# Moving a row scaling from GpSimd to VectorE in a SwiGLU stage, and reordering the queues around it

## The chip, the cores and the metric

The kernel runs on one core of one Trainium2 chip. The time is the device time of one execution in microseconds. An execution is compared with another by its whole device time; the profile's span leaves out a little around it.

## What is computed

One layer of a hybrid encoder for 576 tokens (512 of a prompt and 64 of a sample). The part that matters here is the last one, the SwiGLU feed-forward with hidden width 2816, in fp32:

```python
hf = rms_norm(x, g_ffn)
x = x + (jax.nn.silu(hf @ w_gate) * (hf @ w_up)) @ w_down
```

and after it a final RMS norm. The kernel leaves the norm's factor r (one number for each token, the same in every row of the tile `rstd`, 128x576) out of the matmuls: it has g = (x g_ffn) @ w_gate and u = (x g_ffn) @ w_up without r, and needs silu(g r) * u * r. So every hidden tile of 128x576 is multiplied by `rstd` twice: g before the silu, and the product, or a factor of it, after.

## The kernel before

Tokens lie along the free dimension (576, as two halves of 288, `x_low` and `x_high`). The 2816 hidden columns are 22 tiles of 128. Tiles 0 and 1 are done in an early form; tiles 2 to 21 are twenty **windows** of TensorE, q = 0 to 19 (`NW` = 20, `G` = 19). Each product is split into high and low fp32r parts (three matmuls for one), and in each window the 2x2 blocks (gate and up by low and high tokens, over the halves of the contraction) are done with seven block products instead of eight, in Strassen's manner. These seven products are the **parts**, 12 matmuls of 288 columns each. TensorE's order in a window is part 2, 1, 4, 3, then part 0 of the next tile, then 5 and 6.

The other engines make the operands and take the results, each from a queue of its own in written order, held together by semaphores:

- ScalarE (`window`, lines 1714 to 1740; every activation has line 1311): the high part of each of the seven weight operands (`op_high(j, p)`, p is the next tile), the silu (`gate_silu`), and copies of accumulators out of PSUM (`first_copy`, `chain_copy(1)`, `chain_copy(2)`). Part 5 of TensorE waits for `chain_copy(2)`, which stands behind `op_high(2)` and `op_high(4)`; those wait for the weight sums of VectorE.
- VectorE (`window`, lines 2389 to 2402): `gate_high` (L2378 adds, L2380 multiplies g by `rstd`), `op_rest(6)` (L2339, low part of operand 6), `weight_sum_4` (L2324), `hidden` (L2386 and L2387, the two halves of silu times u), `gate_low` (L2368), `weight_sums` (L2332, L2334, L2335), `up_high` (L2374), `op_rest` 2, 4 and 3 (L2339).
- GpSimd (lines 2766 to 2781): `op_low` 0, 1 and 5 (L2731, low parts of three weight operands), and between them `hidden_scaled(n)` (L2763), the second multiplication by `rstd`, in place on a finished hidden tile. For the last two tiles VectorE does it (L2431).
- SyncE issues the weight loads, two tiles ahead.

After the windows come the twelve steps of the down projection, s = 0 to 11 (`LA` = 10, `LB` = 11), with the same seven parts and the hidden tiles as the moving operand. Its block sums of hidden tiles (`hidden_turn`), their high parts (`hidden_high`, ScalarE) and low parts (`hidden_low`, GpSimd and VectorE; L2756 and L2417) are put between the other work, for the first chunk during the last windows. `x1` to `x8` (L2461) add results of parts into the residual; part 3 of step s waits for `x3(s)`, which empties the bank that part 2 wrote. `D_VEC` lists VectorE's order in this stage and gives the semaphore values. In the last steps ScalarE squares the result, GpSimd adds the squares (`squares_added`) and TensorE sums them for the final norm.

`s_hsc` counts scaled tiles: `hidden_high`, `hidden_turn` and the squares wait for it where they reuse or read a whole chunk.

Of the kernel before, what the change touches and what calls it, by code (L numbers as in the profile page):

```python
# [106 lines left out]
def build(nc, i_, o_, cum_dram):  # L107
# [65 lines left out]
    c = rbase  # L173
# [83 lines left out]
    with ExitStack() as ctx:  # L257
# [77 lines left out]
        s_y, s_yst, s_xg = sem("s_y"), sem("s_yst"), sem("s_xg")  # L335
        s_hsc, s_yp, w_hid = sem("s_hsc"), sem("s_yp"), sem("w_hid")

# [57 lines left out]
        V_LOW = {2: V_LOW2, 4: V_LOW4, 3: V_LOW3}  # L395
        H_C12, H_SCALE, H_LOW, H_HIGH, H_N = 1, 2, 3, 4, 4
        W_POOL = {0: 1, 1: 2, 5: 3}
# [12 lines left out]
        for s in range(ND - 2):  # L410
            D_VEC += [(s - 1, "x7")] if s else []
            D_VEC += [(s, "low6")] if s else []
            D_VEC += [*(((s, "x3"), (s + 1, "s4")) if s == 0 else ((s + 1, "s4"), (s, "x3"))), (s + 1, "s2"), (s + 1, "s6"), (s + 1, "s3"), (s, "x2"), (s, "x5"),
                      (s, "x4"), (s + 1, "low2"), (s + 1, "x1"), (s + 1, "low4"), (s + 1, "low3"), (s, "x6")]
# [892 lines left out]
        def _(act):  # L1307
# [396 lines left out]
            def hidden_high(c, j):  # L1704

                if j in TURNS:
                    turns_made(act, c, TURNS[j])
                else:
                    act.wait_ge(s_hsc, (8, 16, 22)[c])
                if j in D_PLACE[c]:  # L1710
                    act.wait_ge(g_used, D_PLACE[c][j])
                activation(D_HI[c][j], D_SRC[c][j]).then_inc(h_hi[0], 1)

            def window(q):
                p = back(q, -1)
                last = only(q, G)
                op_high(6, q)
                if not only(q, 0):
                    gate_silu(back(q))
                chain_copy(1, q)  # L1720
                op_high(0, p)
                if last:
                    hidden_high(0, 1)
                op_high(1, p)
                op_high(2, p)
                op_high(4, p)
                chain_copy(2, q)
                op_high(3, p)
                if last:
                    hidden_high(0, 4)  # L1730
                    hidden_high(0, 3)
                    down_a21(1)
                else:
                    first_copy(p)
                    quarter_copy(back(q, -2))
                if only(q, G - 2):
                    hidden_high(0, 0)
                elif only(q, G - 1):
                    hidden_high(0, 2)
                op_high(5, p)  # L1740
# [45 lines left out]
            for s in range(LA):  # L1786
# [7 lines left out]
                for j in (0, 1, 2, 4, 3, 5):  # L1794
                    if j == 5:
                        down_a21(s + 2)
                        if s == LA - 1:
                            activation(small[0:96, S_LSD:S_LSD + 1], small[0:96, S_EPS:S_EPS + 1], ACT.Sqrt)
                    down_high(s + 1, j)
                    for made in HIGH_AT.get((s, j), ()):  # L1800
                        hidden_high(*made)
                if s == LA - 1:
                    down_high(LB, 0)

            down_high(LA, 6)
# [38 lines left out]
        def _(dve):  # L1844
# [461 lines left out]
            def early_hidden(t):  # L2306
                dve.wait_ge(g_used, 2 * t + 2)
                dve.wait_ge(s_silu, t + 1)
                v.tensor_tensor(halves(hidf[:, t, :]), two(2 * t + 1), halves(gt), ALU.mult).then_inc(s_hf, 1)
                dve.wait_ge(s_hf, t + 1)  # L2310
# [71 lines left out]
            def hidden(q):  # L2382
                reach(dve, s_silu, 3, 1, q)
                ff_done(dve, 5, q)
                t = q[0] + 2 if q[1] is None else 2 * q[1] + (q[0] + 2)
                v.tensor_tensor(hidf[:, t, x_low], ps[:, q[0] % 2, 0:HT], gt[:, x_low], ALU.mult).then_inc(w_hid, 1)  # L2386
                v.tensor_tensor(hidf[:, t, x_high], gt[:, x_high], ut[:, x_high], ALU.mult).then_inc(w_hid, 1)  # L2387
# [38 lines left out]
            window((G, None))  # L2426

            def hidden_scaled(t):
                dve.wait_ge(w_hid, hid_at(t))
                dve.wait_ge(s_hsc, t)  # L2430
                v.tensor_tensor(hidf[:, t, :], hidf[:, t, :], rstd[:, :], ALU.mult).then_inc(s_hsc, 1)  # L2431

# [56 lines left out]
            for s in range(LA):  # L2489
                if s:  # L2490
                    x7(s - 1)
                else:
                    gate_high((G, None))
                if s == 0:
                    x3(0)
                    down_sum_4(1)
                    hidden((G, None))
                    op_rest(6, (NW, None))
                else:
                    down_low(s, 6)  # L2500
                    down_sum_4(s + 1)
                    x3(s)
                down_sums(s + 1)
# [12 lines left out]
                elif s == 3:  # L2516
                    hidden_low(1, 6)
                elif s == 4:
                    hidden_scaled(20)
                    hidden_scaled(21)  # L2520
            x7(LA - 1)
# [48 lines left out]
        def _(pool):  # L2570
# [162 lines left out]
            def hidden_turn(c, j):  # L2733

                src = D_SRC[c]
                if j == 4:
                    pool.wait_ge(s_hsc, (8, 16, 22)[c])
                    a, b = quarter(hidf, c, 0, x_high), src[0]
# [18 lines left out]

            def hidden_scaled(t):
                if t < 2:
                    pool.wait_ge(s_hf, t + 1)  # L2760
                else:
                    pool.wait_ge(w_hid, hid_at(t))
                g.tensor_tensor(hidf[:, t, :], hidf[:, t, :], rstd[:, :], ALU.mult).then_inc(s_hsc, 1)  # L2763

            TURN_AT = {12: 4, 13: 3, 14: 2}
            for n in range(NW + 1):
                p = (n, None)
                if n == NW:
                    hidden_low(0, 2)
                op_low(0, p)  # L2770
                op_low(1, p)
                if n in TURN_AT:
                    hidden_turn(0, TURN_AT[n])
                elif n == G:
                    hidden_low(0, 0)
                if n < NW:
                    hidden_scaled(n)
                else:
                    hidden_low(0, 1)
                    hidden_low(0, 3)  # L2780
# [7 lines left out]
            def squares_added(m, cols, count, nth_):  # L2788
                after(pool, e_sq, count)
                if nth_ == 1:  # L2790
                    pool.wait_ge(s_hsc, 22)
                    other = hidf[:, 9, cols]
                else:
# [5 lines left out]
                       (2, 1): ((hidden_turn, 1, 5), (hidden_low, 1, 0)), (3, 1): ((hidden_low, 1, 2), (hidden_low, 1, 1)),  # L2799
                       (4, 0): ((hidden_low, 1, 5),), (5, 0): ((hidden_turn, 2, 4),),  # L2800
                       (5, 1): ((hidden_turn, 2, 3), (hidden_turn, 2, 2), (hidden_turn, 2, 5)),
# [12 lines left out]
            squares_added(0, whole, 1, 1)  # L2814
            squares_added(2, whole, 2, 2)
            down_rest(LB, 5)
            squares_added(3, whole, 2, 3)
            squares_added(4, x_low, 3, 4)
# [338 lines left out]
```

## Time and profile before

| | us |
|---|---|
| three runs | 806.45, 806.75, 806.97 (median 806.75) |
| the profiled execution, device time | 806.45 |
| its span | 804.7 |
| TensorE busy in the span | 783.2 (97%) |
| VectorE, ScalarE, GpSimd busy | 559.2, 454.5, 450.4 |

Busy time of TensorE counts overlapping matmuls once. In the timeline view a row is an instruction, or several alike in a row (xN): its start in the span, how long it took, engine, line, tiles written and read, and in brackets how long the engine had sat idle before it and which instruction ended that. The names are those of the program; a PSUM operand is `ps`, all other names are tiles in SBUF, but `p_s4` and its like, which are banks of `ps` too. Instructions of one engine overlap at their ends by about 0.08 us.

### The profile page before, as it was taken

The numbers are of one execution on the slowest core, as the hardware profiler recorded it, in microseconds if no ns is written. First come the engines' busy times: TensorE is split into PE (matmuls) and PEld (weight loads), VectorE is DVE, ScalarE is ACT, GpSimd is POOL, SyncE is SP. The second block draws the span as 40 slices with busy tenths as digits, with TensorE's granted clock in tenths as the row PEclk, the third lists the DMA queues.
The fourth block names the chain that finished last, engine by engine and source line by source line (L and its number), as shares of the span: only waits on it lengthen the run. The fifth ranks groups of instructions, "written<-read, shape, count | busy, mean of one in ns | idle before, by whom it ended". The sixth has DMA issues, their size and how long they took to land.

```text
span 804.7 us, 16014 instructions
## 1 busy us (share of the span) xinstructions
PE 783.2 (97%) x5739; PEld 744.6 (93%) x5739; DVE 559.2 (69%) x1050; ACT 454.5 (56%) x865; POOL 450.4 (56%) x327
## 2 busy tenths in 40 slices
PE   7999999999999999999999999999999998999995
PEld 6987998888888999998999999999999998999995
DVE  6354367887779736457589776766767688888784
ACT  7462565666677334554466555555555665556464
POOL 3665963383214555740465545445764488999945
PEclk9999999999999999999999999999999999999998
DMA  8342432111025333330123233322333122132213
GB/s 265 106 137 95 156 99 69 35 37 37 28 80 185 118 105 106 109 126 28 40 96 108 74 105 104 102 62 96 104 104 103 58 100 98 61 105 92 79 41 118
DMA packets 26506, 75.93 MB, mean 94 GB/s; under 512 B 2880, under 2 KB 7432, under 8 KB 26312
## 3 DMA queue, kind: packets, MB, share of 16 engines
q1 hardware_dynamic: 25888, 74.28, 28.6%
q8 instruction: 36, 0.59, 0.3%
q10 hardware_dynamic: 560, 0.88, 0.3%
q14 instruction: 22, 0.18, 0.1%
HBM read 68.62 MB, written 6.53 MB: 93 GB/s over the span
## 4 chain that ended last, share of the span: by engine, by line
PE 87%; DVE 4%; issue 3%; ACT 3%; POOL 2%; DMA 1%; SPq 0%; POOLq 0%; DVEq 0%; ACTq 0%
PE ps L1173 14%; PE ps L1174 13%; PE ps L1175 13%; PE ps L649 13%; PE ps L651 12%; PE ps L650 12%; PE ps L808 2%; PE ps L826 2%; PE ps L667 1%; PE ps L1078 1%; ACT whi L1311 1%; POOL wlo L2580 1%; DMA wraw<-w_front 1%; PE ps L675 1%; PE ps L791 1%
## 5 line engine op out<-in xcount | busy, mean ns | idle before, releaser
L1311 ACT ACTIVATE whi<-wraw 128x512 fp32r<-128x512 f32 (+3 forms) x150 | 112.8, 755 | 92.7 <-PE ps L1175 46.4
L649 PE MATMUL ps<-hhi,whi 128*128 128x288 f32 x480 | 144.3, 301 | 5.8 <-DVE hlo L1866 5.7
L2731 POOL TENSOR_TENSOR wlo<-wraw,whi 128x512 fp32r<-128x512 f32 x63 | 86.9, 1394 | 106.5 <-ACT whi L1311 106.5
L650 PE MATMUL ps<-hhi,wlo 128*128 128x288 f32 x480 | 142.7, 297 | 0.0
L651 PE MATMUL ps<-hlo,whi 128*128 128x288 f32 x480 | 142.6, 297 | 0.0
L2580 POOL TENSOR_TENSOR wlo<-wraw,whi 128x256 fp32r<-128x256 f32 (+2 forms) x83 | 89.7, 1108 | 83.9 <-ACT whi L1311 83.7
L1173 PE MATMUL ps<-hhi,whi 128*128 128x288 f32 x380 | 112.2, 295 | 2.1 <-ACT sqacc L1311 1.5
L1174 PE MATMUL ps<-hhi,wlo 128*128 128x288 f32 x380 | 111.9, 295 | 0.0
L649 PEld LDWEIGHTS ps<-hhi,whi 128*128 128x128 f32 x480 | 91.1, 190 | 7.5 <-DVE hlo L1866 5.6
L1175 PE MATMUL ps<-hlo,whi 128*128 128x288 f32 x320 | 94.4, 295 | 0.0
L650 PEld LDWEIGHTS ps<-hhi,wlo 128*128 128x128 f32 x480 | 90.9, 189 | 0.2
L651 PEld LDWEIGHTS ps<-hlo,whi 128*128 128x128 f32 x480 | 90.7, 189 | 0.0
L1173 PE MATMUL ps<-th,whi 128*128 128x288 f32 x281 | 83.1, 296 | 0.8 <-issue 0.8
L1174 PE MATMUL ps<-th,wlo 128*128 128x288 f32 x281 | 83.3, 296 | 0.0
L1175 PE MATMUL ps<-tl,whi 128*128 128x288 f32 x272 | 80.5, 296 | 0.0
L1173 PEld LDWEIGHTS ps<-hhi,whi 128*128 128x128 f32 x380 | 71.3, 188 | 2.7 <-issue 1.7
L1311 ACT ACTIVATE whi<-ps 128x512 fp32r<-128x512 f32 (+1 forms) x92 | 50.3, 583 | 38.4 <-DVE s L2334 28.0
L1174 PEld LDWEIGHTS ps<-hhi,wlo 128*128 128x128 f32 x380 | 71.4, 188 | 0.0
L1175 PEld LDWEIGHTS ps<-hlo,whi 128*128 128x128 f32 x320 | 60.0, 188 | 0.0
L1311 ACT ACTIVATE probs<-probs,small 128x128 f32<-128x128 f32 (+4 forms) x72 | 40.1, 557 | 32.8 <-DVE small L2027 32.5
L1173 PEld LDWEIGHTS ps<-th,whi 128*128 128x128 f32 x281 | 53.1, 189 | 1.0 <-issue 1.0
L2786 POOL TENSOR_TENSOR wlo<-wraw,whi 128x512 fp32r<-128x512 f32 (+1 forms) x33 | 44.1, 1345 | 17.6 <-ACT whi L1311 17.6
(372 smaller groups left out, 2253.9 us busy)
## 6 DMA issues: line engine op xcount, KB each, us to landing
wraw<-w_ff SPq DMA_DIRECT2D x44, 512.0 KB, 4.1
wraw<-w_front SPq DMA_DIRECT2D x41, 512.0 KB, 3.7
wraw<-w_down SPq DMA_DIRECT2D x16, 512.0 KB, 4.1
wraw<-w_down SPq DMA_DIRECT2D x8, 384.0 KB, 3.6
wraw<-w_front SPq DMA_DIRECT2D x7, 384.0 KB, 3.5
xa<-x_t SPq DMA_DIRECT2D x8, 288.0 KB, 5.1
xs<-x_t SPq DMA_DIRECT2D x7, 288.0 KB, 5.2
out_y<-xb SPq DMA_DIRECT2D x3, 576.0 KB, 3.1
```

The source lines that it names most:

```text
L649: nc.tensor.matmul(out, lh, rh, start=start, stop=False)
L650: nc.tensor.matmul(out, ll, rh, start=False, stop=False)
L651: return nc.tensor.matmul(out, lh, rl, start=False, stop=stop)
L808: mm = nc.tensor.transpose(ps[:, 2 + s % 2, 128 * kb:128 * kb + 128], probs[:, P_AT[u] + 128 * kb:P_AT[u] + 128 * kb + 128], ident[:, :])
L826: mm = nc.tensor.matmul(ps[64 * e:64 * e + 64, 4, 128 * kb:512], va[:, g, kb, h + e, :], pt[e][:, 512 * kb:512 * kb + 512 - 128 * kb], sta ...
L1173: nc.tensor.matmul(out, wh, xh, start=k == 0 and j in W_STARTS, stop=False, skip_group_check=True)
L1174: nc.tensor.matmul(out, wl, xh, start=False, stop=False, skip_group_check=True)
L1175: mm = nc.tensor.matmul(out, wh, xl, start=False, stop=k == kn - 1, skip_group_check=True)
L1311: return nc.scalar.activation(out, src, func, **kw)
L2580: mm = g.tensor_tensor(wlo[:, b % 3, c], wraw[:, b % 2, c], f(whi[:, b % 3, c]), ALU.subtract)
L2731: g.tensor_tensor(w_operand(1, j), src, f(w_operand(0, j)), ALU.subtract).then_inc(g_lo, 1)
L2786: g.tensor_tensor(down_operand(s, 1, j), src, f(down_operand(s, 0, j)), ALU.subtract).then_inc(g_lo, 1)
```

## The change

The second multiplication by `rstd` leaves GpSimd. VectorE does it on the gate: `gt` = silu(g r) is multiplied by `rstd` again, and the hidden tile is the product of that and u. Each `hidden` gets one more 128x576 instruction with a wait for its own result, and `hidden_scaled` (twenty on GpSimd, two on VectorE) and `s_hsc` are gone. In ScalarE's window `op_high(0)` goes ahead of the silu. On GpSimd, `op_low(0)` of n = 20 goes ahead of `hidden_low(0, 2)`. In step 0 of the down projection VectorE's `op_rest(6)`, the sum for step 1 and `hidden` come ahead of `x3(0)`. The load of the square root's table on ScalarE goes from before `down_high(LA, 5)` to behind `down_high(LB, 0)`, `squares_added(3)` goes ahead of `down_rest(LB, 5)` and `hidden_turn(2, 4)` half a step ahead.

```diff
-        H_C12, H_SCALE, H_LOW, H_HIGH, H_N = 1, 2, 3, 4, 4
+        H_C12, H_SCALE, H_AGAIN, H_LOW, H_HIGH, H_N = 1, 2, 3, 4, 5, 5
...
-            D_VEC += [*(((s, "x3"), (s + 1, "s4")) if s == 0 else ((s + 1, "s4"), (s, "x3"))), (s + 1, "s2"), (s + 1, "s6"), (s + 1, "s3"), (s, "x2"), (s, "x5"),
+            D_VEC += [(s + 1, "s4"), (s, "x3"), (s + 1, "s2"), (s + 1, "s6"), (s + 1, "s3"), (s, "x2"), (s, "x5"),
...
                 else:
-                    act.wait_ge(s_hsc, (8, 16, 22)[c])
+                    act.wait_ge(w_hid, hid_at((7, 15, 21)[c]))
...
                 op_high(6, q)
+                op_high(0, p)
                 if not only(q, 0):
                     gate_silu(back(q))
                 chain_copy(1, q)
-                op_high(0, p)
...
                     if j == 5:
                         down_a21(s + 2)
-                        if s == LA - 1:
-                            activation(small[0:96, S_LSD:S_LSD + 1], small[0:96, S_EPS:S_EPS + 1], ACT.Sqrt)
...
                 if s == LA - 1:
                     down_high(LB, 0)
+                    activation(small[0:96, S_LSD:S_LSD + 1], small[0:96, S_EPS:S_EPS + 1], ACT.Sqrt)
...
             def early_hidden(t):
                 dve.wait_ge(g_used, 2 * t + 2)
                 dve.wait_ge(s_silu, t + 1)
+                v.tensor_tensor(gt, gt, rstd[:, :], ALU.mult).then_inc(s_eg, 1)
+                dve.wait_ge(s_eg, t + 1)
...
             def hidden(q):
                 reach(dve, s_silu, 3, 1, q)
+                v.tensor_tensor(gt, gt, rstd[:, :], ALU.mult).then_inc(w_hid, 1)
                 ff_done(dve, 5, q)
+                reach(dve, w_hid, H_AGAIN, H_N, q)
...
-            def hidden_scaled(t):
-                dve.wait_ge(w_hid, hid_at(t))
-                dve.wait_ge(s_hsc, t)
-                v.tensor_tensor(hidf[:, t, :], hidf[:, t, :], rstd[:, :], ALU.mult).then_inc(s_hsc, 1)
...
                 else:
                     gate_high((G, None))
+                op_rest(6, (NW, None)) if s == 0 else down_low(s, 6)
+                down_sum_4(s + 1)
                 if s == 0:
-                    x3(0)
-                    down_sum_4(1)
                     hidden((G, None))
-                    op_rest(6, (NW, None))
-                else:
-                    down_low(s, 6)
-                    down_sum_4(s + 1)
-                    x3(s)
+                x3(s)
...
-                elif s == 4:
-                    hidden_scaled(20)
-                    hidden_scaled(21)
...
             for n in range(NW + 1):
                 p = (n, None)
+                op_low(0, p)
                 if n == NW:
                     hidden_low(0, 2)
-                op_low(0, p)
                 op_low(1, p)
...
-                if n < NW:
-                    hidden_scaled(n)
-                else:
+                elif n == NW:
                     hidden_low(0, 1)
                     hidden_low(0, 3)
                 op_low(5, p)
...
-                       (4, 0): ((hidden_low, 1, 5),), (5, 0): ((hidden_turn, 2, 4),),
+                       (4, 0): ((hidden_low, 1, 5),), (4, 1): ((hidden_turn, 2, 4),),
...
             squares_added(2, whole, 2, 2)
+            squares_added(3, whole, 2, 3)
             down_rest(LB, 5)
-            squares_added(3, whole, 2, 3)
```

## Rows read from the trace of the kernel before

**Rows 1.** The page's first lines: span and busy time of each engine.
```profile
span 804.7 us, 16014 instructions
...
PE 783.2 (97%) x5739; PEld 744.6 (93%) x5739; DVE 559.2 (69%) x1050; ACT 454.5 (56%) x865; POOL 450.4 (56%) x327
```

**Rows 2.** The timeline of VectorE in one window, from its start at 551.98.
```profile
551.98 0.46 DVE L2378 TENSOR_TENSOR tmp<-ps,sqacc 128x288 f32<-128x288 f32 x1 [2.00 <-PE ps L1175]
552.47 0.76 DVE L2380 TENSOR_TENSOR tmp<-tmp,rstd 128x576 f32<-128x576 f32 x1
553.15 0.69 DVE L2339 TENSOR_TENSOR wlo<-s,whi 128x512 fp32r<-128x512 f32 x1
...
554.35 0.45 DVE L2386 TENSOR_TENSOR hidf<-ps,tmp 128x288 f32 x1
554.71 0.45 DVE L2387 TENSOR_TENSOR hidf<-tmp 128x288 f32 x1
555.32 0.46 DVE L2368 TENSOR_TENSOR tmp<-ps,tmp 128x288 f32<-128x288 f32 x1 [0.16 <-DVE hidf L2387]
...
556.42 0.69 DVE L2334 TENSOR_TENSOR s<-wraw,ps 128x512 f32<-128x512 f32 x1
```

**Rows 3.** The timeline of ScalarE in the same window.
```profile
551.98 0.63 ACT L1311 ACTIVATE whi<-s 128x512 fp32r<-128x512 f32 x1 [0.97 <-PE ps L1175]
553.26 0.69 ACT L1311 ACTIVATE tmp<-tmp 128x576 f32<-128x576 f32 x1 [0.65 <-DVE tmp L2380]
...
555.16 0.64 ACT L1311 ACTIVATE whi<-wraw 128x512 fp32r<-128x512 f32 x1 [0.40 <-PE ps L1175]
...
561.54 0.63 ACT L1311 ACTIVATE whi<-wraw 128x512 fp32r<-128x512 f32 x1 [0.62 <-PE ps L1175]
```

**Rows 4.** The timeline of GpSimd in the same window.
```profile
554.84 1.49 POOL L2731 TENSOR_TENSOR wlo<-wraw,whi 128x512 fp32r<-128x512 f32 x1 [2.48 <-ACT whi L1311]
...
562.25 1.29 POOL L2731 TENSOR_TENSOR wlo<-wraw,whi 128x512 fp32r<-128x512 f32 x1 [3.29 <-ACT whi L1311]
```

**Rows 5.** All runs of GpSimd's line 2763: duration ns min/median/max, starts, shape.
```profile
L2763 POOL TENSOR_TENSOR hidf<-hidf,rstd x20: 1423/1444/1872, 435.7 to 649.5; 128x576 f32<-128x576 f32 x20
```

**Rows 6.** The timeline of TensorE in the same window: first matmul of part 5.
```profile
559.74 0.30 PE L1173 MATMUL ps<-hhi,whi 128*128 128x288 f32 x1
```

**Rows 7.** GpSimd and VectorE starting 0.04 us apart, timelines around 363.
```profile
363.03 0.73 POOL L2580 TENSOR_TENSOR wlo<-wraw,whi 128x256 fp32r<-128x256 f32 x1
...
363.07 1.30 DVE L2226 TENSOR_TENSOR mql<-mqf,mqh 128x576 fp32r<-128x576 f32 x1
```

**Rows 8.** Window 19, from 652.48: timelines of GpSimd, VectorE and TensorE.
```profile
653.33 3.19 POOL L2756 TENSOR_TENSOR pa<-paf,hlo 128x1152 fp32r<-128x1152 f32 x1
...
653.90 3.17 DVE L2339 TENSOR_TENSOR wlo<-s,whi 128x512 fp32r<-128x512 f32 x1
...
658.46 0.44 DVE L2368 TENSOR_TENSOR tmp<-ps,tmp 128x288 f32<-128x288 f32 x1
...
661.86 0.37 PE L1173 MATMUL ps<-hhi,whi 128*128 128x288 f32 x1 [1.46 <-ACT sqacc L1311]
```

**Rows 9.** Step 0 of the down projection: timelines of VectorE and of TensorE.
```profile
668.71 0.45 DVE L2461 TENSOR_TENSOR xb<-ps,xb 128x288 f32<-128x288 f32 x1
...
669.91 0.29 PE L1173 MATMUL ps<-hhi,whi 128*128 128x288 f32 x1
...
672.49 0.40 PE L1173 MATMUL ps<-pb,whi 128*128 128x288 f32 x1 [0.83 <-POOL wlo L2786]
...
677.78 0.37 PE L1173 MATMUL ps<-th,whi 128*128 128x288 f32 x1 [0.80 <-issue]
```

**Rows 10.** The last steps: timelines of ScalarE and of TensorE.
```profile
772.87 1.28 ACT L1311 ACT_TABLE_LOAD   x1
774.16 0.20 ACT L1311 ACTIVATE small<-small 96x1 f32<-96x1 f32 x1
...
780.95 0.37 PE L1173 MATMUL ps<-hhi,whi 128*128 128x288 f32 x1 [0.68 <-DVE xb L2461]
```

More of the change, by code:

```diff
@@ L335, in build @@
         s_y, s_yst, s_xg = sem("s_y"), sem("s_yst"), sem("s_xg")
-        s_hsc, s_yp, w_hid = sem("s_hsc"), sem("s_yp"), sem("w_hid")
+        s_eg, s_yp, w_hid = sem("s_eg"), sem("s_yp"), sem("w_hid")
         d_vec = s_lat, 4
@@ L2736, in hidden_turn @@
                 if j == 4:
-                    pool.wait_ge(s_hsc, (8, 16, 22)[c])
+                    pool.wait_ge(w_hid, hid_at((7, 15, 21)[c]))
+                    if c == 0:
+                        pool.wait_ge(s_hf, 2)
                     a, b = quarter(hidf, c, 0, x_high), src[0]
@@ L2756, in hidden_low @@
                 g.tensor_tensor(D_LO[c][j], D_SRC[c][j], f(D_HI[c][j]), ALU.subtract).then_inc(h_lopool[0], 1)
-            def hidden_scaled(t):
-                if t < 2:
-                    pool.wait_ge(s_hf, t + 1)
-                else:
-                    pool.wait_ge(w_hid, hid_at(t))
-                g.tensor_tensor(hidf[:, t, :], hidf[:, t, :], rstd[:, :], ALU.mult).then_inc(s_hsc, 1)
             TURN_AT = {12: 4, 13: 3, 14: 2}
@@ L2775, in _ @@
                     hidden_low(0, 0)
-                if n < NW:
-                    hidden_scaled(n)
-                else:
+                elif n == NW:
                     hidden_low(0, 1)
@@ L2790, in squares_added @@
                 if nth_ == 1:
-                    pool.wait_ge(s_hsc, 22)
+                    pool.wait_ge(w_hid, hid_at(21))
                     other = hidf[:, 9, cols]
```

## The prediction, made before the changed kernel was run

> **What bounds the kernel now.** Read the page's engine line first: TensorE is busy for 783.2 of 804.7 us [rows 1], so an edit on another engine moves the time only where it makes TensorE wait or ends a wait. Next, TensorE's own rows, looking for brackets: from the first window to the last but one there are none, and the windows follow each other every 11.2 us (19 steps of L2763 between 435.7 and 649.5 [rows 5]). The waits in and behind the windows are few: 1.46 us at part 5 of window 19 [rows 8], then three of about 0.8 at the end of step 0 of the down projection (0.83 the first, 0.80 the last) [rows 9], and one of 0.68 at 780.95 [rows 10]. Some 4.6 us in all is what this change could win at these places. Last, the timelines of VectorE, ScalarE and GpSimd in one window, to see how late each may get before TensorE notices.
>
> **What hides VectorE in a window.** Part 5 starts at 559.74 [rows 6] and waits for `chain_copy(2)`, behind two operand copies, behind `weight_sums`, behind `gate_low` (L2368, 555.32 [rows 2]). Window 19 shows this chain taut: `gate_low` at 658.46, part 5 at 661.86 with a wait in front [rows 8], 3.40 us later. So part 5 goes on time if `gate_low` starts by 559.74 - 3.40 = 556.34. It starts at 555.32, so the cover is 1.02 us. All that delays VectorE beyond that stops TensorE, in every window.
>
> **The port.** The added multiplication reads `gt` and `rstd`, both in SBUF. The rows show what such an instruction does beside GpSimd, whose instructions here all read two SBUF tiles. At 653.33 GpSimd started 1152 columns and VectorE's L2339 (`s` and `whi`, both SBUF) came at 653.90 and took 3.17 instead of 0.69 [rows 2, 8]: it ended at 657.07, 0.55 after GpSimd's end at 656.52. Seen from the other side: L2387 ran from 554.71 to 555.16, and GpSimd's L2731, started at 554.84, took 1.49 instead of 1.29 and ended 1.17 after it [rows 2, 4]. VectorE's instructions with a PSUM operand run through untouched beside GpSimd (L2334, 0.69 [rows 2]). Who starts first goes first, even by 0.04 us: GpSimd at 363.03, VectorE at 363.07 took 1.30 [rows 7]. So the blocked one ends, after the end of the other: on VectorE 0.69 - 0.14 = 0.55 for 512 columns, so 0.76 - 0.14 = 0.62 for 576 and 0.45 - 0.14 = 0.31 for 288; on GpSimd 1.17 for 512.
>
> The Trainium skill, page "SBUF — State Buffer", section "Who interferes with whom", states it as a rule: a VectorE instruction with two SBUF inputs contends with a GpSimd instruction that reads SBUF, and whichever issues first has the shared pair for the whole instruction. The trace agrees (3.17 for 0.69). Taken to the letter, the blocked one would start at the other's end and take its full time; each of the three blocks below would cost 0.12 to 0.14 more, some 0.4 us a window on top of the sum.
>
> **A window after the change,** step by step on the clock of the window shown:
> 1. ScalarE's `op_high(0)` now follows the copy of 551.98 (0.63) and starts a tenth before that ends and is over by about 553.13. The silu still waits for L2380 and keeps its 553.26 [rows 3]: this move costs ScalarE nothing, it fills its 0.65 of idle time.
> 2. GpSimd follows ScalarE by 0.08 (561.54 + 0.63, then 562.25 [rows 3, 4]), so `op_low(0)` comes at 553.21 and no longer at 554.84. VectorE's L2339 came at 553.15, 0.06 ahead, and has the port until its end at 553.84. GpSimd ends at 553.84 + 1.17 = 555.01.
> 3. The new multiplication comes where L2386 stood, at 554.35 (the silu is over at 553.95). GpSimd has the port; it ends at 555.01 + 0.62 = 555.63.
> 4. `hidden` waits for it: L2386 at 555.66 (0.03 from end to start, as between L2378 and L2380 [rows 2]), L2387 at 556.02. But ScalarE's next copy ends at 555.16 + 0.64 = 555.80 [rows 3], GpSimd starts `op_low(1)` at 555.88, 0.14 ahead of L2387, and runs to 557.17. L2387 ends at 557.17 + 0.31 = 557.48.
> 5. `gate_low` at 557.40, 2.08 late against a cover of 1.02. Part 5 at 557.40 + 3.40 = 560.80 instead of 559.74: 1.06, and the first matmul behind a wait takes 0.07 longer (0.37 for 0.30 [rows 8]). I take **1.1 us a window**.
>
> TensorE then goes on from part 5 into parts 6, 2 and 1, on which steps 1 to 5 hang, so the next window repeats this and nothing is made up. What is left of VectorE's lateness at the window's end goes into its idle time there, 2.00 us [rows 2]. Bounds: the multiplication's own time, 0.76 and 0.03 less the 0.16 of idle time at L2368 [rows 2], is 0.63, under the cover, so 0 below; above, with GpSimd's `op_low(0)` ahead of L2339 as well, 1.4 (the second rival). 18 windows (q = 1 to 18): **19.8**, from 0 to 25.6. Window 0 has no `hidden`, only the two early ones ahead of it that make VectorE late: between 0 and 1.1, I take 0.5.
>
> **What leaves GpSimd** is 20 times 1.44 us [rows 5]. It stands behind `op_low(1)` with nothing waiting for GpSimd in a window, so it gives nothing there.
>
> **Window 19 and step 0.** Here GpSimd's queue counts, and the chain has to be followed the same way; times from the window's start (652.48 before). `hidden_turn(0, 5)` on VectorE starts 1.4 before and `op_low(5)` of GpSimd gets the port behind it, to 1.1; L2380 to 1.7; `op_low(0)` to 2.9; L2339 to 3.4; `hidden_low(0, 2)`, 2.6 once it has the port (653.90 to 656.52 [rows 8]), to 5.9; the new multiplication to 6.6; `op_low(1)` to 7.7; L2387 to 8.0. `gate_low` at 7.95 stands against 5.98 before [rows 8]: 2.0 more of the wait at part 5. In step 0, `x3(0)` ran at 668.71, right behind L2380, in time for part 3 at 669.91 [rows 9]. Now it is behind `op_rest(6)`, a weight sum, the multiplication and `hidden`, with GpSimd's `op_low(5)` and `hidden_low(0, 3)` in the port between them: I get its end 23.1 after the window's start, and part 3 at 23.2, where it could have gone at 19.4. That is 3.8 of a new wait, but behind it the three waits of about 0.8 are gone, since GpSimd works on meanwhile. The last of them ended at 677.78, 25.3 after the start; the same matmul comes at 28.1. Together **2.8**, with bounds of -4.2 (all four waits gone: 1.46, 0.83, 0.8, 0.80 and four times 0.07) and 5.8 (2.0 and 3.8, with the old waits kept).
>
> **The last steps.** The table load of 1.28 at 772.87 [rows 10] and the root of 0.20 lie in idle time of ScalarE. Behind `down_high(LB, 0)` they push `down_high(LA, 6)` by about 1.1; VectorE's low part of it was itself blocked by GpSimd until 0.7 later, so 0.4 of it comes through to the wait at 780.95 [rows 10]. `squares_added(3)` ahead of `down_rest(LB, 5)` puts an addition of 576 columns, about 1.4 us like L2763's [rows 5], in front of a part that I estimate to have about 1 to spare: 0.3. Together **0.7**, between 0 and 2.5. The moved `hidden_turn(2, 4)` and VectorE's two scalings that go at 724 lie where TensorE doesn't wait: nothing.
>
> The page "ScalarE: Activation LUTs", section "What ACT_TABLE_LOAD costs", of the Trainium skill gives about 2.66 us for a load, 1.28 and a drain of 1.38. By it the last steps would cost 1.4 more. Here the root follows at 774.16, right behind the 1.28 [rows 10].
>
> **Sum** against the profiled execution, 806.45 (its span of 804.7 and 1.75 around it; 0.3 under the median): 0.5 + 19.8 + 2.8 + 0.7 = 23.8, so **830.2**.
>
> **The rivals.**
> - *The port is lost once less.* If L2387 starts ahead of GpSimd's `op_low(1)`, `gate_low` is at 556.37, in the cover, and only 0.5, 2.8 and 0.7 are left: 810.4. My margin is 0.14 us in a chain of three estimates, each good to a few hundredths, and it is the same in all windows. 0.12.
> - *`op_low(0)` gets ahead of L2339.* The margin is 0.06. Then L2339 ends at 555.05, the multiplication at 556.3, `op_low(1)` at 557.47, L2387 at 557.78: 0.3 more in each of 18 windows, 836 at 1.4 a window. 0.12.
> - *Faster:* GpSimd's queue is what TensorE waits for at 672.49 and on, and the 3.19 us of `hidden_low(0, 2)` in front of L2339 made the wait of window 19 [rows 8, 9]. If the multiplication stays in its cover everywhere (0.63 late of 1.02) and `op_low(0)` ahead of `hidden_low(0, 2)` lets L2339 through, the four waits go: 806.45 - 4.2 = 802.3. It decides at whether VectorE meets GpSimd in the port in windows 1 to 18 once or twice. For it: 0.63 is less than 1.02. Against it: the rows on the port. 0.08.
> - Anything between, such as windows that alternate: 0.06, and 0.62 for the forecast.
>
> **Range and chances.** The forecast's own bounds are about 826 to 834. With the second rival to 837; down to 820 takes in half of the cases between. Left out are the first and third rivals, 2 in 10. This kernel's runs tell 0.2% (1.6 us) from no change: faster 0.08, the same 0.03, slower 0.89.
>
> **What would show it.** In the changed profile, part 5 of each window from 1 to 18 has a wait of about 1 us ended by ScalarE's copy into `sqacc`; the windows follow each other every 12.3 us; the instruction that is L2387 here takes 1.4 to 1.5 instead of 0.45, the new multiplication about 1.27 instead of 0.76, and GpSimd's first L2731 about 1.8. Step 0 has a wait before part 3, ended by L2461. If TensorE shows no wait in the windows, the forecast is wrong at step 4; if it shows 1.3 or more, at step 2.

## The result and the profile after

The changed kernel takes **830.5 us** (829.38 to 831.07 in four runs) against 806.86 for the kernel before in the same comparison (806.45 to 807.16): ratio 1.0291, 95% interval 1.0274 to 1.0309. It is slower by 23.6 us, 0.3 us above the forecast of 830.2. The profiled execution took 830.62, its span is 828.8 against 804.7. Line numbers have moved: `gate_high` is L2379 and L2381, the low parts of VectorE are L2340, the added multiplication is L2385, the two halves of `hidden` are L2389 and L2390, `gate_low` is L2369, `x3` and its like L2459, GpSimd's `op_low` is L2722 and `hidden_low` L2749.

From the page, its head and TensorE's costliest line that shows a wait (busy, mean ns of one, then the idle time ahead of it and who ended most of that); they answer to [rows 1]:

```profile
span 828.8 us, 16029 instructions
...
PE 789.6 (95%) x5739; PEld 746.7 (90%) x5739; DVE 597.1 (72%) x1070; ACT 450.1 (54%) x865; POOL 429.5 (52%) x307
...
L1173 PE MATMUL ps<-hhi,whi 128*128 128x288 f32 x380 | 114.4, 301 | 20.8 <-ACT sqacc L1311 16.0
```

GpSimd lost 21 us of work and VectorE gained 38, though 20 new multiplications and two early ones less the two old scalings are only 15 us at 0.76 each: the rest is time in which VectorE stood blocked. GpSimd's scalings were 28.9 us (20 times 1.44 [rows 5]); it lost less, since one of its low parts in each window is now blocked too. TensorE's waits name the place. The view of waits for TensorE, from the windows on (total us, times, longest):

```profile
PE ps L1173 <- ACT sqacc L1311: 16.0, 19, 2.2
PE ps L1173 <- DVE xb L2459: 4.8, 2, 3.6
PE ps L1173 <- DVE hidf L2389: 1.0, 1, 1.0
...
PE ps L1173 <- POOL wlo L2770: 0.4, 1, 0.4
```

The first row is 18 waits of 0.75 to 0.82, one in each of windows 1 to 18, and one of 2.23 in window 19. Here is the window that starts at 561.65, then window 19 (from 671.38) and `x3(0)`, in VectorE's timeline:

```profile
561.65 0.46 DVE L2379 TENSOR_TENSOR tmp<-ps,sqacc 128x288 f32<-128x288 f32 x1 [1.18 <-PE ps L1175]
562.15 0.76 DVE L2381 TENSOR_TENSOR tmp<-tmp,rstd 128x576 f32<-128x576 f32 x1
562.82 0.69 DVE L2340 TENSOR_TENSOR wlo<-s,whi 128x512 fp32r<-128x512 f32 x1
563.43 0.69 DVE L2325 TENSOR_TENSOR ps<-ps,wraw 128x512 f32<-128x512 f32 x1
564.03 1.25 DVE L2385 TENSOR_TENSOR tmp<-tmp,rstd 128x576 f32<-128x576 f32 x1
565.42 0.46 DVE L2389 TENSOR_TENSOR hidf<-ps,tmp 128x288 f32 x1
565.80 1.37 DVE L2390 TENSOR_TENSOR hidf<-tmp 128x288 f32 x1
567.09 0.45 DVE L2369 TENSOR_TENSOR tmp<-ps,tmp 128x288 f32<-128x288 f32 x1
...
671.38 0.46 DVE L2379 TENSOR_TENSOR tmp<-ps,sqacc 128x288 f32<-128x288 f32 x1
...
679.36 0.45 DVE L2369 TENSOR_TENSOR tmp<-ps,tmp 128x288 f32<-128x288 f32 x1
...
694.00 0.44 DVE L2459 TENSOR_TENSOR xb<-ps,xb 128x288 f32<-128x288 f32 x1
```

GpSimd's timeline in the same window:

```profile
562.89 1.77 POOL L2722 TENSOR_TENSOR wlo<-wraw,whi 128x512 fp32r<-128x512 f32 x1 [0.85 <-ACT whi L1311]
565.55 1.29 POOL L2722 TENSOR_TENSOR wlo<-wraw,whi 128x512 fp32r<-128x512 f32 x1 [0.90 <-ACT whi L1311]
```

Read the two against each other. GpSimd comes at 562.89, 0.07 behind L2340, and takes 1.77. The weight sum L2325, with one operand in PSUM, runs wholly inside that time and takes its usual 0.69. L2385 comes while GpSimd has the port and takes 1.25 instead of 0.76 (as L2381, the same shape, just above). L2390 comes at 565.80, 0.25 behind GpSimd's second, and takes 1.37 instead of 0.45 [rows 2]. So `gate_low` starts 5.44 after the window's start and not 3.34 [rows 2], 2.1 late.

TensorE's timeline: part 5 of that window, and then part 5 of window 19, part 3 of step 0 with what follows, and the two waits of the last steps:

```profile
570.34 0.40 PE L1173 MATMUL ps<-hhi,whi 128*128 128x288 f32 x1 [0.76 <-ACT sqacc L1311]
570.58 0.29 PE L1174 MATMUL ps<-hhi,wlo 128*128 128x288 f32 x1
570.71 0.30 PE L1175 MATMUL ps<-hlo,whi 128*128 128x288 f32 x1
...
682.75 0.37 PE L1173 MATMUL ps<-hhi,whi 128*128 128x288 f32 x1 [2.23 <-ACT sqacc L1311]
...
694.59 0.37 PE L1173 MATMUL ps<-hhi,whi 128*128 128x288 f32 x1 [3.63 <-DVE xb L2459]
...
695.61 0.44 PE L1173 MATMUL ps<-hhi,whi 128*128 128x288 f32 x1
695.85 0.44 PE L1174 MATMUL ps<-hhi,wlo 128*128 128x288 f32 x1
...
804.47 0.37 PE L1173 MATMUL ps<-hhi,whi 128*128 128x288 f32 x1 [1.14 <-DVE xb L2459]
...
811.05 0.40 PE L1173 MATMUL ps<-hidlo,whi 128*128 128x288 f32 x1 [0.37 <-POOL wlo L2770]
```

In a window the matmul ahead of part 5 starts at 569.29 and the next at 570.34: 1.05 where 0.13 is the step between matmuls, so 0.92 is lost; and the first step behind the wait is 0.24 instead of 0.13, another 0.10. That is **1.02 us a window**, and the windows follow each other every 12.18 us instead of 11.17. One more wait is new and was not named by the forecast: part 0 in window 19 starts at 678.70 with a bracket of 0.98, ended by L2389, 4 us ahead of part 5. By the starts of the same matmuls, 1.2 of the 2.0 us that window 19 loses up to part 5 are lost there and 0.8 at part 5. Behind the 3.63 us wait there is something that the forecast did not have: 14 matmuls, from 695.37 to 698.49, follow each other every 0.24 us instead of 0.13. The granted clock says why (stretches by windows view: us, busy times of PE, PEld, DVE, ACT, POOL, then PEclk, DMA share and GB/s):

```profile
683.00:694.50 11.50, 7.96 (x60) 7.73 (x59) 11.36 (x15) 7.69 (x11) 7.94 (x4) 1.00 0.24 73
694.50:699.00 4.50, 4.41 (x22) 4.44 (x23) 3.62 (x7) 2.17 (x4) 4.50 (x2) 0.62 0.13 52
699.00:800.00 101.00, 100.43 (x752) 99.84 (x751) 79.09 (x143) 54.34 (x91) 83.91 (x50) 1.00 0.27 85
```

0.62 is a mean of the two levels: for 3.4 of the 4.5 us TensorE ran at 1.2 GHz and not at 2.4. The Trainium skill ("TensorE: Matmul & The Clock Gate", section "Back-to-back issue gap") gives the step at 1.2 GHz as columns divided by the clock, 0.24 us for 288 columns; the trace agrees.

The balance of this execution, by TensorE's starts: up to the start of window 19, 18.9 us have been added (671.38 against 652.48 [rows 8]): about 18.3 in windows 1 to 18, 0.3 in window 0 and 0.4 ahead of it. From there to the matmul ahead of part 3 of the last step, whose successor stands in [rows 10], it took 131.66 (to 803.04) instead of 127.49: **4.2**. From there to the end 1.0. Together 24.1, the difference of the spans.

### The profile page after: what moved, and what is told of

Same layout as the page of the kernel before. It is cut to its first block, busy times and chain, and to the rows that moved or that the text cites. A ratio compares the mean times of both kernels' runs of the same rounds, so it can differ in the third digit from the quotient of the medians.

```text
span 828.8 us, 16029 instructions
## 1 busy us (share of the span) xinstructions
PE 789.6 (95%) x5739; PEld 746.7 (90%) x5739; DVE 597.1 (72%) x1070; ACT 450.1 (54%) x865; POOL 429.5 (52%) x307
## 4 chain that ended last, share of the span: by engine, by line
PE 82%; DVE 7%; issue 4%; ACT 4%; POOL 1%; DMA 1%; ACTq 0%; SPq 0%; POOLq 0%; DVEq 0%
PE ps L1173 13%; PE ps L649 13%; PE ps L1175 12%; PE ps L1174 12%; PE ps L651 12%; PE ps L650 12%; PE ps L808 2%; PE ps L826 2%; ACT sqacc L1311 1%; DVE wlo L2340 1%; PE ps L667 1%; PE ps L1078 1%; ACT whi L1311 1%; DVE tmp L2385 1%; DMA wraw<-w_front 1%
## 5 line engine op out<-in xcount | busy, mean ns | idle before, releaser
L2722 POOL TENSOR_TENSOR wlo<-wraw,whi 128x512 fp32r<-128x512 f32 x63 | 93.3, 1482 | 146.7 <-ACT whi L1311 146.6
L2459 DVE TENSOR_TENSOR xb<-ps,xb 128x288 f32<-128x288 f32 x86 | 38.0, 453 | 25.1 <-PE ps L1175 24.9
```

Source lines behind the costliest of these rows:

```text
L2459: v.tensor_tensor(xb[:, m, cols], ps[:, bank, 0:HT], xb[:, m, cols], ALU.add).then_inc(d_vec[0], 1)
L2722: g.tensor_tensor(w_operand(1, j), src, f(w_operand(0, j)), ALU.subtract).then_inc(g_lo, 1)
```

## Experiments

Unless said otherwise each starts from the changed kernel, and "windows" means the distance from one window to the next.

**1. `op_high(0)` put back.** This takes away one of the three blocks in a window.

```diff
                 op_high(6, q)
-                op_high(0, p)
                 if not only(q, 0):
                     gate_silu(back(q))
                 chain_copy(1, q)
+                op_high(0, p)
```

> The changed kernel with one edit undone: op_high(0) of ScalarE stands behind chain_copy(1) again, so GpSimd's op_low(0) comes at 2.87 us after a window's start and not at 1.24. Port theory (the new multiplication and the high half of hidden each lose the port once to GpSimd): the multiplication now starts first, is over 0.5 us earlier, op_low(0) is the blocked one and ends about 4.3 after the window's start; only the high half is still blocked, by about 0.8. gate_low is about 1.2 late instead of 2.1, so the wait at part 5 falls from 1.02 us a window to 0.1 to 0.2, and the time to 814 to 816. Rival (the multiplication's own time and its wait make VectorE late, the port only stretches records): VectorE has the same instructions and waits as the changed kernel, so the windows stay at 12.19 us and the time at 830.

Measured: 811.78 us (811.34 to 813.43), ratio to the kernel before 1.0066 (1.0049 to 1.0083). VectorE's timeline in a window:

```profile
552.89 0.46 DVE L2379 TENSOR_TENSOR tmp<-ps,sqacc 128x288 f32<-128x288 f32 x1 [1.18 <-PE ps L1175]
...
555.26 0.74 DVE L2385 TENSOR_TENSOR tmp<-tmp,rstd 128x576 f32<-128x576 f32 x1
...
556.52 0.95 DVE L2390 TENSOR_TENSOR hidf<-tmp 128x288 f32 x1
557.40 0.45 DVE L2369 TENSOR_TENSOR tmp<-ps,tmp 128x288 f32<-128x288 f32 x1
```

L2385 takes its own time, 0.74, and only L2390 is blocked. `gate_low` is 4.51 behind the window's start, and part 5 has no bracket; only the 0.24 step of its first matmul is left, windows 11.27. The time came out 2 to 4 us under what was expected, since the cover is larger than I had it (below). So 18.7 of the 23.6 us need the move of `op_high(0)` beside the multiplication. VectorE has the same instructions and the same waits here as in the changed kernel: that it has more to do by itself is not what costs them.

**2. The move alone,** in the kernel before: the same two lines, no added multiplication.

> The kernel before with ScalarE's op_high(0) ahead of the silu and nothing else of the change. Port theory: op_low(0) comes behind L2339 and is over before the high half of hidden (two SBUF inputs) starts; nothing on VectorE is blocked in the windows and they stay at 11.17 us; the time is 806 to 808, the same as before. A rival in which the move itself costs the time (ScalarE's queue, weights made too early) would show the windows at 12 us here: 825.

Measured: 806.66 us (805.92 to 807.32), ratio 0.9996 (0.9987 to 1.0006), windows 11.17. The move by itself costs nothing. The multiplication without the move, with all the other edits in place, costs 4.8 us (experiment 1). The other 18.7 come from the two together.

**3. The halves of `hidden` swapped,** the half with two SBUF operands first.

```diff
-        H_C12, H_SCALE, H_AGAIN, H_LOW, H_HIGH, H_N = 1, 2, 3, 4, 5, 5
+        H_C12, H_SCALE, H_AGAIN, H_LOW, H_HIGH, H_N = 1, 2, 3, 5, 5, 5
...
-                v.tensor_tensor(hidf[:, t, x_low], ps[:, q[0] % 2, 0:HT], gt[:, x_low], ALU.mult).then_inc(w_hid, 1)
                 v.tensor_tensor(hidf[:, t, x_high], gt[:, x_high], ut[:, x_high], ALU.mult).then_inc(w_hid, 1)
+                v.tensor_tensor(hidf[:, t, x_low], ps[:, q[0] % 2, 0:HT], gt[:, x_low], ALU.mult).then_inc(w_hid, 1)
```

> The changed kernel with the two halves of hidden in the other order: the high half (two SBUF inputs) directly behind the new multiplication, then the low half (one input from PSUM). The same instructions and the same number of waits. Port theory, step 4 of the prediction: the high half starts about 0.2 us ahead of GpSimd's op_low(1) instead of 0.2 behind it, so GpSimd is the one that waits (about 1.5 to 1.6 us for 1.29), gate_low is 1.05 to 1.1 late, and the wait at part 5 falls from 1.02 us a window to 0.2 or less: 812 to 815. Rival (own time and waits): nothing changes, 830.

Measured: 817.02 us (816.39 to 818.48), ratio 1.0122 (1.0105 to 1.0139). VectorE's timeline:

```profile
543.24 0.46 DVE L2379 TENSOR_TENSOR tmp<-ps,sqacc 128x288 f32<-128x288 f32 x1 [1.27 <-PE ps L1175]
...
545.61 1.25 DVE L2385 TENSOR_TENSOR tmp<-tmp,rstd 128x576 f32<-128x576 f32 x1
547.03 0.46 DVE L2389 TENSOR_TENSOR hidf<-tmp 128x288 f32 x1 [0.17 <-DVE tmp L2385]
...
547.89 0.46 DVE L2369 TENSOR_TENSOR tmp<-ps,tmp 128x288 f32<-128x288 f32 x1
```

and GpSimd's:

```profile
547.14 1.50 POOL L2722 TENSOR_TENSOR wlo<-wraw,whi 128x512 fp32r<-128x512 f32 x1 [0.89 <-ACT whi L1311]
```

This is the forecast's step 4 turned round: the half is 0.11 ahead of GpSimd and takes 0.46, GpSimd takes 1.50 for 1.29. `gate_low` is at 4.65 and the windows are at 11.42. The order is confirmed; the time missed the expected 812 to 815, upward: 0.25 a window, and at the end of the windows a wait of 2.2, ahead of part 0 in window 19, and one of 4.0, ahead of part 3 of step 0, each followed by matmuls at 0.24 us (10 and 18 of them).

**4. The multiplication made short,** to 16 of 576 columns. The second factor is so left out for most of the output of tiles 2 to 21.

```diff
-                v.tensor_tensor(gt, gt, rstd[:, :], ALU.mult).then_inc(w_hid, 1)
+                v.tensor_tensor(gt[:, 0:16], gt[:, 0:16], rstd[:, 0:16], ALU.mult).then_inc(w_hid, 1)
```

> The changed kernel with the new multiplication in the windows cut to 16 of its 576 columns, waits and queues unchanged; most of the second factor is left out of the result. Both theories expect most of the loop's loss to go, in different amounts: port theory says the multiplication still stands blocked until GpSimd's op_low(0) is over, to 3.05 after the window's start, gate_low is 0.5 late, inside the cover of 1.02, windows 11.17 us and a time of 809 to 812. Own time alone would leave gate_low 0.1 late.

Measured once: 810.49 us, windows 11.17. Nothing is lost in them. VectorE's timeline and GpSimd's:

```profile
554.43 0.66 DVE L2385 TENSOR_TENSOR tmp<-tmp,rstd 128x16 f32<-128x16 f32 x1
```

```profile
553.29 1.77 POOL L2722 TENSOR_TENSOR wlo<-wraw,whi 128x512 fp32r<-128x512 f32 x1 [0.84 <-ACT whi L1311]
```

This shows the block without any work to speak of: 16 columns take 0.66 us and end at 555.09, 0.03 behind GpSimd's end at 555.06. `gate_low` is then 3.92 behind the window's start, 0.58 late, inside the cover.

**5. An instruction of the same place with one SBUF operand.** In the windows `hidden` repeats `weight_sum_4` (512 columns, one operand and the result in PSUM) where the multiplication stood; the second factor is left out of tiles 2 to 20.

```diff
-            def hidden(q):
+            def hidden(q, p=None):
...
-                v.tensor_tensor(gt, gt, rstd[:, :], ALU.mult).then_inc(w_hid, 1)
+                if p is None:
+                    v.tensor_tensor(gt, gt, rstd[:, :], ALU.mult).then_inc(w_hid, 1)
+                else:
+                    sums_done(dve, 4, p)
+                    v.tensor_tensor(weight_sum(4, p), p_a21, w_raw(p)[:, 1, 512:1024], ALU.add).then_inc(w_hid, 1)
...
-                    hidden(back(q))
+                    hidden(back(q), p)
```

> The changed kernel with the new multiplication of the windows replaced by an instruction of nearly the same length that has one input in PSUM and one in SBUF: weight_sum_4 once more (512 columns, 0.69 us for 0.76), with a wait for the first sum ahead of it, so its start is 0.03 to 0.14 later; the second factor is left out of tiles 2 to 20. Port theory: it isn't blocked by GpSimd, is over about 3.2 after the window's start and not 3.6, the high half of hidden starts 0.1 to 0.2 us ahead of GpSimd's op_low(1), gate_low is 0.8 to 0.9 late, inside the cover; windows 11.17 to 11.2, time 809 to 813. (If the high half loses that close race, the windows go back to about 12.2: then nothing is told apart.) Rival (own time and waits): it has as many instructions, one wait more and 0.07 us less, so windows of 12.1 to 12.2 us and 828 to 830.

Measured: 810.52 us (810.44 to 811.59), ratio 1.0046 (1.0031 to 1.0062), windows 11.17. In VectorE's timeline the added instruction is L2389 and the half of `hidden` with two SBUF operands L2394:

```profile
555.11 0.70 DVE L2389 TENSOR_TENSOR ps<-ps,wraw 128x512 f32<-128x512 f32 x1
...
556.33 0.45 DVE L2394 TENSOR_TENSOR hidf<-tmp 128x288 f32 x1
556.69 0.45 DVE L2369 TENSOR_TENSOR tmp<-ps,tmp 128x288 f32<-128x288 f32 x1
```

and in GpSimd's:

```profile
553.85 1.78 POOL L2726 TENSOR_TENSOR wlo<-wraw,whi 128x512 fp32r<-128x512 f32 x1 [0.84 <-ACT whi L1311]
```

GpSimd runs from 553.85 to 555.63. The added instruction starts 0.52 ahead of that end and takes 0.70, to 555.81; blocked, 512 columns would end 0.55 behind GpSimd [rows 8], at 556.18. Ready sooner, the half is ahead of GpSimd's next one and takes 0.45. `gate_low` is at 4.08 and nothing waits. This settles the cause: not an instruction more on VectorE, but its second SBUF operand beside GpSimd, makes the 18.4 us. The added instruction also writes to PSUM where the multiplication writes to SBUF; that this is not the difference is shown by L2368 and L2334, which read one operand from PSUM, write to SBUF beside GpSimd and take their own 0.46 and 0.69 [rows 2] (GpSimd's two L2731 there run from 554.84 [rows 4] to 557.58). The Trainium skill has it as a rule, "SBUF — State Buffer", section "Who interferes with whom": with at most one SBUF input, and outside its 2-port modes, VectorE doesn't contend with GpSimd. The trace agrees: 0.70, begun while GpSimd's 1.78 ran.

**6. Step 0 and the last steps put back.** First both together (VectorE's `x3(0)` ahead of the sum, `hidden` and `op_rest(6)` as in the kernel before, the early root and the order of `squares_added(3)`), then each alone.

```diff
...
                 if s == 0:
+                    x3(0)
+                    down_sum_4(1)
                     hidden((G, None))
...
-                    activation(small[0:96, S_LSD:S_LSD + 1], small[0:96, S_EPS:S_EPS + 1], ACT.Sqrt)
...
-            squares_added(3, whole, 2, 3)
             down_rest(LB, 5)
+            squares_added(3, whole, 2, 3)
```

> The changed kernel with two stretches in the order of before: step 0 of the down projection (x3(0) directly behind gate_high, D_VEC accordingly) and the last steps (the root's table load before down_high(LA, 5), squares_added(3) behind down_rest(LB, 5)). The windows stay at 12.19 us in every theory. Theory A, the wait is moved and not added (GpSimd's queue ends step 0 in either order): the 3.6 us wait at part 3 of step 0 goes, waits of 0.8 to 1.3 at the three parts behind it come back, and what is gained there is mainly the 1.4 us that twelve matmuls at half clock take behind the long wait: 1 to 2. Theory B, the wait at part 3 is a loss by itself: 4 to 5. The last steps give back 1.1 us in both (the waits at 804.5 and 811.1 fall by 0.45 and 0.55 or more). So 827.5 to 828.5 by A, 824.5 to 825.5 by B.

Measured: 828.89 us (827.43 to 830.04), ratio 1.0274 (1.0259 to 1.029). In place of the wait of 3.63 stand two, 1.01 and 2.02, without slow matmuls behind them; the last steps' waits are those of before. The time is 0.4 above the range of theory A and far from that of B: the wait is in the main moved and not added. I took from this that the order of step 0 makes the slow stretch. To test that, step 0 alone:

> The changed kernel with only the order of step 0 put back (x3(0) right behind the start of the step, the hidden tile behind it); the last steps stay as changed. Theory A: in the changed kernel the 3.63 us wait ahead of part 3 is followed by 14 matmuls at 0.24 us instead of 0.13 (granted clock 0.62 for 4.5 us), and the shorter waits of this order leave the clock at full; the waits themselves only move. Then 830.5 less the 1.4 of slow matmuls less some 0.6 that the divided waits are shorter in sum: 828.5 to 829.4, no matmul at 0.24 there. Theory B: the slow stretch costs nothing that another wait would not cost anyway: 830.2 to 830.8.

Measured: 829.2 us (828.81 to 830.91), ratio 1.0279 (1.0265 to 1.0293), no slow stretch in the profile: as its theory A said. The next runs show that this was no proof. The last steps, the root alone:

> The changed kernel with only the early root of ScalarE (with its table load) put back ahead of down_high(LB, 5). If the root behind down_high(LB, 0) is what lengthens TensorE's gap at 804.47 from 0.98 to 1.43, that gap is back at 0.98 and the time is 0.4 less, 830.1; the gap of 0.67 at 811.05 stays. If the addition of squares is what lengthens both, nothing changes: 830.5.

Measured: 829.12 us (828.55 to 829.72), ratio 1.0273 (1.0259 to 1.0287). The gap of 1.43 is back at 0.98, the one of 0.66 stays. The additions alone:

> The changed kernel with only down_rest(LB, 5) put back ahead of squares_added(3) on GpSimd. If the addition in front of it is what makes TensorE wait at 811.05 (gap 0.67), that gap goes and the one of 1.43 at 804.47 stays: 0.5 to 0.7 less, 829.8 to 830.0. If the root made both, nothing changes: 830.5.

Measured: 828.72 us (828.38 to 830.45), ratio 1.0272 (1.0258 to 1.0286). The gap of 0.66 is gone, the one of 1.43 stays. Both:

> The changed kernel with both edits of the last steps put back (early root of ScalarE; down_rest(LB, 5) ahead of squares_added(3)), step 0 as changed. If the two costs add up, TensorE's gap before part 3 of the last step is 0.98 instead of 1.43 and the one of 0.66 behind it is gone, 1.1 less than the changed kernel with the clock falling at the same place: 829.4 where 14 matmuls at 0.24 us come behind the wait ahead of part 3 of step 0, about 828.0 where they come behind part 5 of window 19 (and then the wait ahead of part 3 is 2.1 and not 3.6). If one of them hides the other, only 0.5 to 0.7 less.

Measured: 828.28 us (827.91 to 829.85), ratio 1.0271 (1.0257 to 1.0285): 0.98 and no second gap. So the two edits cost 0.45 and 0.53 (0.66 less the usual step) and add up. But all three kernels are 1.4 to 2.2 under the changed one and not 0.4 to 1.0, and in all three profiles the slow matmuls stand at another place, behind part 5 of window 19, though up to there their instructions are the same.

**7. The changed kernel once more.**

> The changed kernel itself once more, to see whether the place where TensorE's clock falls belongs to the kernel or to the execution. Execution: the profile shows the 14 matmuls at 0.24 us either behind part 5 of window 19, with 2.1 of wait ahead of part 3 of step 0, and then the profiled execution takes 829.0 to 829.6; or behind part 3 with 3.6 of wait, and then 830.3 to 831.0; and the five times spread over both. Kernel: always behind part 3, all times 830.2 to 831.1.

Measured: 830.44 us (829.22 to 831.18), ratio 1.0294 (1.028 to 1.0308), the profiled execution 829.22. The timeline of TensorE in this execution:

```profile
682.75 0.37 PE L1173 MATMUL ps<-hhi,whi 128*128 128x288 f32 x1 [2.23 <-ACT sqacc L1311]
...
683.96 0.44 PE L1175 MATMUL ps<-hlo,whi 128*128 128x288 f32 x1
684.20 0.44 PE L1173 MATMUL ps<-hhi,whi 128*128 128x288 f32 x1
...
694.58 0.37 PE L1173 MATMUL ps<-hhi,whi 128*128 128x288 f32 x1 [2.10 <-DVE xb L2459]
694.79 0.30 PE L1174 MATMUL ps<-hhi,wlo 128*128 128x288 f32 x1
...
695.47 0.29 PE L1173 MATMUL ps<-hhi,whi 128*128 128x288 f32 x1
```

and its windows view, columns as above:

```profile
683.90:687.40 3.50, 3.50 (x17) 3.50 (x16) 2.61 (x4) 2.33 (x4) 2.07 (x1) 0.53 0.00 0
...
694.50:699.00 4.50, 4.42 (x33) 4.45 (x34) 4.36 (x9) 2.07 (x4) 4.50 (x2) 1.00 0.10 40
```

The same program, part 5 at the same time to 0.01 us: here the clock was at 1.2 GHz from 683.9 to about 687.2, behind the wait of 2.23, and at full behind part 3; in the first profile it was the other way round. Part 3 starts at 694.58 and 694.59, since VectorE, which TensorE waits for, doesn't care; the slow stretch only shortens that wait from 3.63 to 2.10. Behind part 3 nothing takes it up, and the matmul ahead of part 3 of the last step comes at 801.58 instead of 803.04: 1.46 us. So in these two executions the stretch costs 1.5 us in one and nothing in the other, and this kernel's ten times spread by 2.0 us, 829.2 to 831.2. And the order of step 0 is worth next to nothing by itself: in the execution where the stretch costs nothing, from the start of window 19 it takes 130.2 us to that matmul as changed, against 130.1 with `x3(0)` put back (experiment 6).

**8. What is left when the dear part is dropped.** The kernel before with two edits only: `op_high(0)` ahead of the silu, and on GpSimd `hidden_low(0, 2)` behind both `op_low` of n = 20 (in the change it is behind the first alone).

```diff
...
             for n in range(NW + 1):
                 p = (n, None)
-                if n == NW:
-                    hidden_low(0, 2)
                 op_low(0, p)
                 op_low(1, p)
+                if n == NW:
+                    hidden_low(0, 2)
```

> The kernel before (second multiplication on GpSimd) with two orders changed, to see whether the port theory also finds something in the kernel before: ScalarE's op_high(0) ahead of the silu, and for the last tile GpSimd's hidden_low(0, 2) behind op_low(0) and op_low(1), so that its 2.6 us don't stand in the port in front of VectorE's L2339 in window 19. Port theory: the wait of 1.5 at part 5 of window 19 falls to 0.2 or less; GpSimd's queue then ends step 0, so part of it comes back at the three waits of 0.8 there: 804.8 to 806.0, faster by 0.1 to 0.25%. Rival (GpSimd's queue is the bound over the whole stretch, and its order doesn't matter): the sum of the four waits stays 4.0 to 4.2 and the time 806.5 to 807.

Measured: 805.64 us (804.53 to 806.31, 11 runs), ratio 0.9981 (0.9972 to 0.999): faster than the kernel before by 0.2%. The wait of 1.46 in window 19 [rows 8] is gone, as VectorE's timeline shows:

```profile
653.46 0.68 DVE L2339 TENSOR_TENSOR wlo<-s,whi 128x512 fp32r<-128x512 f32 x1
```

It took 3.17 behind `hidden_low(0, 2)` [rows 8]. TensorE's first wait at the end of step 0 grew from 0.83 [rows 9] to 1.1 in return.

## Why the prediction came out where it did

**Steps 1 to 5, the window: the mechanism holds, its size was 8% too large.** From the window's start, forecast and measured: GpSimd ends `op_low(0)` at 3.03 and 3.01; the multiplication ends at 3.65 and 3.63; L2390 ends at 5.50 and 5.52; `gate_low` starts at 5.42 and 5.44. One piece of step 4 was off: L2389 starts 0.14 behind the multiplication's end, not 0.03, so L2390 lost to GpSimd by 0.25 and not by 0.14. What missed is the cover in step 5. I took 3.40 us from `gate_low` to part 5 out of window 19 [rows 8]; in a window of the middle it is 570.34 - 567.09 = 3.25, so the cover is 1.17 and not 1.02. Four kernels measure it: `gate_low` later by 0.74 costs 0 (experiment 5), by 1.17 only the slow first step, 0.10 (1), by 1.31 0.25 (3), by 2.10 1.02 (the changed kernel). The term is 18 x 1.02 = 18.4, not 19.8. Window 0: 0.3, not 0.5. (The forecast's upper bound, 18 windows at 1.4, is 25.2 and not 25.6.)

**Window 19 and step 0: 2.8 forecast, 4.2 in one profile, 2.7 in the other.** `gate_low` at 7.98 (7.95 forecast), `x3(0)` done at 23.06 (23.1), part 3 at 23.2 (23.2), the three waits of 0.8 gone: VectorE and GpSimd went as forecast. That part 0 would wait for `hidden` in window 19 was not in it; this changes where the 2.0 us are lost and not how many they are. The matmul that stood at 677.78 [rows 9], forecast at 28.1, came at 29.6 in one profile and at 28.1 in the other. The step "that is 3.8 of a new wait" stopped at the wait's end and priced what follows at full clock. Where the clock falls behind it, 1.5 more are lost. The list of waits in the kernel before left out one of 0.47 at 722.14; it is still there, 0.45, and enters no term.

**The last steps: 0.7 forecast, 1.0 measured.** The root 0.45 (0.4); `squares_added(3)` 0.53 where I had 0.3, since part 5's operand had less to spare than the 1 us I estimated without a row.

**The sum.** Without the slow stretch the terms are 0.3, 18.4, 2.7 and 1.0, 22.4 us, and that execution takes 829.2 (22.8 over the profiled one of before; 0.4 us arose ahead of the windows). With it, 23.9 and 830.6. The forecast of 23.8 came out at the time of the first profiled execution, and so near the median, because a window term 1.4 too high and a clock term 1.5 too low nearly cancelled. The accuracy of the total is partly luck; that of the window is not.

**The rivals.** "The port is lost once less" did not come about, and experiments 1 and 3 price it: with one block less the kernel takes 812 to 817, more than the 810.4 that I gave it. "`op_low(0)` gets ahead of L2339" did not either: it came 0.07 behind in the window shown. The faster rival is wrong in two places. In the windows VectorE is blocked twice, so the cover doesn't hold. And even where it holds (experiments 4 and 5), the kernels take 810.5 and not 802.3: the wait ahead of part 3 of step 0 stays at 3.2 to 3.6. Its part on `hidden_low(0, 2)` was right, and is what experiment 8 uses, with 1.5 us (807.1 to 805.64 in the same comparison) and not 4.2.

**Open.** Why the clock falls in one execution behind the wait of 2.23 and in another behind that of 3.63. It fell in all nine profiles with step 0 as changed: in four behind part 5 of window 19, in four behind part 3 of step 0, and in experiment 3 behind part 0 in window 19 and again behind part 3. It fell at none of these places in the two with `x3(0)` put back, whose instructions are the same up to beyond the first place. Whether that is chance was not tested; the times of these two kernels without a profile spread as widely (828.4 to 830.0 and 828.8 to 830.9), so other executions of theirs may have had such a stretch. The three profiles without the multiplication and with step 0 as before have no wait of over 1.5 us there and no such stretch.

## What to carry to other kernels

Before work is moved from GpSimd to VectorE, count for each VectorE instruction the SBUF operands, and lay the starts of both engines side by side: an instruction with two of them costs its own time plus what is left of GpSimd's, and 0.76 us became 2.1 us of lateness here. A move that fills idle time on a third engine can be what brings the two together: test edits in pairs, as each of these was harmless or nearly so alone. And a forecast that meets the total should still be checked term by term, in more than one execution.

## What the runs showed of the hardware that was not expected

- TensorE's clock can fall to 1.2 GHz behind waits of 2 to 4 us in an otherwise dense stream, for 10 to 18 matmuls (0.24 us each, not 0.13), at different places in two executions of one program. In these two its cost was 1.5 us and nothing: in the second TensorE had to wait for VectorE soon after.
- The step from the first matmul of part 5 to the second is 0.24 instead of 0.13 in experiment 1, where it has no bracket at all, the same as behind the waits of 0.76; behind those of 2.23 and 3.63 it is 0.21.
- The engine that comes first gets the port even by 0.02 us: in experiment 8 L2339 started at 653.46, GpSimd at 653.48, and L2339 took 0.68, GpSimd 1.82 for 1.29.
